# Gate and up of ten of eleven column blocks as 2x2 block products, half of them by seven products, in a two-block network on one core

## Chip, cores, metric

One NeuronCore of a Trainium2 chip runs the whole forward pass. The metric is the device time of one execution in microseconds (us).

## What is computed

Two blocks over 256 tokens of width 2048, in float32. The first block has two layers; each adds a mixer and then a feed-forward. The change concerns the feed-forward, twice in the program:

```
def swiglu(hn, w_gate, w_up, w_down):
    return (jax.nn.silu(hn @ w_gate) * (hn @ w_up)) @ w_down
...
h = h + swiglu(rms_norm(h, ffn_norm[i]), ffn_w_gate[i], ffn_w_up[i], ffn_w_down[i])
```

`w_gate` and `w_up` are 2048 x 5632, `w_down` is 5632 x 2048, each with its own values for each layer.

## The kernel before

**Tiles.** Tokens are two tiles of 128 (`t`), the width is 16 k tiles of 128 (`KT`), and 5632 is 44 k tiles or 11 column blocks of 512 (`NPAIR`). `plan` (L118) lays the program out as a list of blocks, a product of all tokens with 512 columns of one matrix each. A layer's feed-forward is gate 0, up 0, gate 1, up 1, ... up 10, then four `resid` blocks of `down` with 44 k tiles.

**Split products.** Activations and weights are kept as a high part (float32r) and the rest: `xh`, `xl` for x, `fh`, `fl` for the hidden features, `w_hi`, `w_lo` for the weights. Each product is three matmuls (L1110 to L1112): high x high, high x low, low x high. TensorE loads a 128x128 tile of the activations and streams 512 weight columns.

**The stream of weights.** SyncE loads two k tiles (512 KB) at a time into `raw`, a ring of four (L526). ScalarE casts each k tile to `w_hi` (L763), VectorE subtracts it from `raw` to give `w_lo` (L1653), TensorE multiplies. `w_hi` and `w_lo` are rings of eight k tiles (`RING`), so both engines may run up to eight tiles ahead. Every engine follows the same list of blocks (`run_blocks`, L419, where columns 1 to 10 of a feed-forward are a hardware loop) in its own `stream`, and does the rest of the work in hooks at fixed k tiles: `after(p, k, blk)` for the block before, `during(blk, k)` for this one.

**Around gate and up.** Two PSUM banks of each block alternate with two of the next (`acc`, L352). After gate, ScalarE writes silu(gate) to `gs` (L620). After up, VectorE multiplies it in (L1417, `hb`) and transposes 32x32 blocks (L1422, back into `gs`). GpSimd puts these blocks in place with 16 copies of 32x256 (`place`, L1868, copies at L1872) into `f_feat`. ScalarE rounds that to `fh` (L625) and VectorE subtracts to `fl` (L1427). `place_all` (L1887) is GpSimd's loop over the eleven columns. The same placing serves other blocks (`place_rows`, L1875).

**Other lines named below.** L1390 adds a finished block to `h`. L1911 is a GpSimd multiplication in the attention, 128x1024. L1788 is a VectorE operation there that reads PSUM. L1703 is a VectorE multiplication with both inputs in SBUF.

## Time and profile before

| | |
|---|---|
| three runs | 2630.94, 2634.95, 2635.56 us, median 2634.95 |
| span of the profiled execution (its own time is not given) | 2632.1 us |
| gating of the eleven columns (L1417) | layer 0: from 520.9 to 956.6 us; the last of layer 1 at 1950.8 us |
| instructions | 35044 |

The span runs from the first to the last instruction. An engine's busy time counts its work and not its waits. A VectorE, ScalarE or GpSimd record lasts from the start of an operation to its end, with any wait for a shared resource in it; matmul records overlap, so the distance from one to the next is what a matmul costs.

### The profile page before, as it was taken

The numbers are of one execution on the slowest core, as the hardware profiler recorded it, in microseconds if no ns is written. First come the engines' busy times: TensorE is split into PE (matmuls) and PEld (weight loads), VectorE is DVE, ScalarE is ACT, GpSimd is POOL, SyncE is SP. The second block draws the span as 40 slices with busy tenths as digits, with TensorE's granted clock in tenths as the row PEclk, the third lists the DMA queues.
The fourth block names the chain that finished last, engine by engine and source line by source line (L and its number), as shares of the span: only waits on it lengthen the run. The fifth ranks groups of instructions, "written<-read, shape, count | busy, mean of one in ns | idle before, by whom it ended". The sixth has DMA issues, their size and how long they took to land.

```text
span 2632.1 us, 35044 instructions
## 1 busy us (share of the span) xinstructions
PE 2596.2 (99%) x12057; PEld 2150.5 (82%) x12057; DVE 1615.9 (61%) x2553; ACT 1268.6 (48%) x2393; POOL 413.7 (16%) x632
## 2 busy tenths in 40 slices
PE   9999989999999999999999999999999999999998
PEld 7778877888888888888788888888888888888876
DVE  6876756665555555555566665656565555575666
ACT  6544345544444444445455545454544444444443
POOL 1000011021222221110033131313131112120000
PEclk9999999999999999999999999999999999999999
DMA  7553225666666665566555656566656555656564
GB/s 225 176 153 104 73 96 143 186 198 190 197 188 200 186 208 195 193 193 223 178 169 192 205 180 206 182 201 187 196 192 200 194 194 151 182 175 181 177 235 155
DMA packets 251411, 477.47 MB, mean 181 GB/s; under 512 B 19336, under 2 KB 23168, under 8 KB 250656
## 3 DMA queue, kind: packets, MB, share of 16 engines
q1 hardware_dynamic: 246064, 467.92, 56.8%
q10 hardware_dynamic: 4656, 7.15, 0.8%
q8 instruction: 68, 1.11, 0.2%
q0 software_dynamic: 576, 0.90, 0.1%
q14 instruction: 47, 0.39, 0.0%
HBM read 473.82 MB, written 2.10 MB: 181 GB/s over the span
## 4 chain that ended last, share of the span: by engine, by line
PE 91%; DVE 5%; ACT 1%; issue 1%; DMA 0%; ACTq 0%; SPq 0%; POOL 0%; DVEq 0%
PE ps L1110 28%; PE ps L1112 28%; PE ps L1111 28%; DVE gs L1335 1%; DVE w_lo L1653 1%; PE ps L1175 1%; PE ps L876 1%; PE ps L1161 1%; ACT w_hi L763 1%; DVE gs L1333 0%; ACT e_s L858 0%; PE ps L1165 0%; PE ps L1096 0%; PE ps L1094 0%; PE ps L1095 0%
## 5 line engine op out<-in xcount | busy, mean ns | idle before, releaser
L1653 DVE TENSOR_TENSOR w_lo<-raw,w_hi 128x512 fp32r<-128x512 f32 (+1 forms) x1776 | 1205.9, 717 | 721.1 <-ACT w_hi L763 718.1
L763 ACT CAST w_hi<-raw 128x512 fp32r<-128x512 f32 (+1 forms) x1776 | 1027.9, 620 | 723.6 <-PE ps L1112 493.2
L1110 PE MATMUL ps<-w_hi,xh 128*128 128x512 f32 (+1 forms) x2464 | 969.7, 394 | 7.7 <-DVE w_lo L1653 6.8
L1112 PE MATMUL ps<-w_hi,xl 128*128 128x512 f32 (+1 forms) x2464 | 957.4, 389 | 0.0
L1111 PE MATMUL ps<-w_lo,xh 128*128 128x512 f32 (+1 forms) x2464 | 956.7, 388 | 0.0
L1110 PEld LDWEIGHTS ps<-w_hi,xh 128*128 128x128 f32 x2464 | 463.7, 188 | 106.7 <-DVE w_lo L1653 15.5
L1112 PEld LDWEIGHTS ps<-w_hi,xl 128*128 128x128 f32 x2464 | 463.3, 188 | 96.1
L1111 PEld LDWEIGHTS ps<-w_lo,xh 128*128 128x128 f32 x2464 | 463.8, 188 | 90.7
L1110 PE MATMUL ps<-w_hi,fh 128*128 128x512 f32 x1056 | 414.5, 393 | 3.5 <-DVE w_lo L1653 3.5
L1111 PE MATMUL ps<-w_lo,fh 128*128 128x512 f32 x1056 | 411.4, 390 | 0.0
L1112 PE MATMUL ps<-w_hi,fl 128*128 128x512 f32 x1056 | 411.4, 390 | 0.0
L1872 POOL COPY extra<-gs 32x256 f32<-32x256 f32 x352 | 221.1, 628 | 744.0 <-DVE gs L1422 730.3
L1110 PEld LDWEIGHTS ps<-w_hi,fh 128*128 128x128 f32 x1056 | 198.5, 188 | 48.9 <-issue 8.8
L1112 PEld LDWEIGHTS ps<-w_hi,fl 128*128 128x128 f32 x1056 | 198.5, 188 | 41.8
L1111 PEld LDWEIGHTS ps<-w_lo,fh 128*128 128x128 f32 x1056 | 198.6, 188 | 40.4
L1872 POOL COPY extra<-hb 32x256 f32<-32x256 f32 x176 | 110.4, 628 | 413.3 <-DVE hb L1551 406.4
L1845 POOL TENSOR_TENSOR stat<-stat 128x2 f32<-128x2 f32 (+2 forms) x10 | 12.2, 1221 | 759.3 <-DVE stat L1822 272.0
L1417 DVE SCALAR_TENSOR_TENSOR hb<-ps,stat,gs 128x512 f32<-128x512 f32 x44 | 31.0, 747 | 93.8 <-PE ps L1112 93.8
L620 ACT ACTIVATE gs<-ps,stat 128x512 f32<-128x512 f32 x44 | 27.9, 685 | 84.5 <-PE ps L1112 84.5
L625 ACT CAST fh<-extra 128x512 f32 (+1 forms) x44 | 25.2, 619 | 68.8 <-POOL extra L1872 68.8
L556 ACT ACTIVATE gs<-h 128x512 f32<-128x512 f32 x40 | 25.3, 632 | 64.2 <-DVE h L1390 63.7
L1390 DVE TENSOR_TENSOR h<-ps,h 128x512 f32<-128x512 f32 x40 | 25.7, 685 | 48.5 <-PE ps L1112 48.5
(302 smaller groups left out, 1123.8 us busy)
## 6 DMA issues: line engine op xcount, KB each, us to landing
raw<-in_ffn_w_gate SPq DMA_DIRECT2D x176, 512.0 KB, 4.5
raw<-in_ffn_w_up SPq DMA_DIRECT2D x176, 512.0 KB, 4.5
raw<-in_ffn_w_down SPq DMA_DIRECT2D x176, 512.0 KB, 4.4
raw<-in_w_in SPq DMA_DIRECT2D x112, 512.0 KB, 4.1
raw<-in_even_w_in SPq DMA_DIRECT2D x80, 512.0 KB, 3.6
raw<-in_odd_w_in SPq DMA_DIRECT2D x64, 512.0 KB, 4.4
raw<-in_odd_w_out SPq DMA_DIRECT2D x32, 512.0 KB, 4.6
raw<-in_w_out SPq DMA_DIRECT2D x32, 512.0 KB, 4.8
```

The lines of the kernel that those rows point to most:

```text
L620: act.activation(gs[:, t, :], acc(p, t), ACT.Silu, scale=rstd[:, p.norm, t:t + 1]).then_inc(evac_act, 1)
L763: act.copy(w_tile(w_hi, w2_hi, blk, k), raw[:, slot, kk, 0:blk.width]).then_inc(hi_ready, 1)
L876: ins = pe.transpose(halves(bank + c)[:, kk, P * t:P * (t + 1)], rows(t, 2 * c + kk), ident)
L1110: pe.matmul(acc(blk, t), hi_x[:, blk.kt0 + k, tok], hi_w, start=(k == 0), stop=False)
L1111: pe.matmul(acc(blk, t), hi_x[:, blk.kt0 + k, tok], lo_w, start=False, stop=False)
L1112: ins = pe.matmul(acc(blk, t), lo_x[:, blk.kt0 + k, tok], hi_w, start=False, stop=(k == blk.nk - 1))
L1161: ins = pe.matmul(quarters(y_bank(lv) + half)[:, i, :], dL[:, hd, :], dE[:, hd, :], start=True, stop=True)
L1175: ins = pe.matmul(quarters(e_bank(lv) + half)[:, i, :], dD[:, hd, :], dY[:, hd, :], start=True, stop=True)
L1335: ins = STT(dst[:, lag:SEQ], src[:, 0:SEQ - lag], w, dst[:, lag:SEQ], ALU.mult, ALU.add)
L1417: STT(hb[:, t, :], acc(p, t), rstd[:, p.norm, t:t + 1], gs[:, t, :], ALU.mult, ALU.mult).then_inc(evac_dve, 1)
L1653: TT(w_tile(w_lo, w2_lo, blk, k), raw[:, slot, kk, 0:w], w_tile(w_hi, w2_hi, blk, k).bitcast(F32), ALU.subtract).then_inc(lo_ready, 1)
L1872: ins = gp.tensor_copy(dst[32 * c:32 * c + 32, :, :, q, :], blocks_of[32 * q:32 * q + 32, :, :, c, :])
```

## The change

Gate and up of column 0 stay as they are. Each later column becomes one `Super` ("sb"): gate and up together, in eight steps of two k tiles. With x as 2x2 blocks (token tile by k tile) and the weights as 2x2 blocks (k tile by gate or up), a plain step makes 8 block products, 24 matmuls. Steps 0, 2, 4 and 6 are "seven" steps: 7 block products, 21 matmuls. An entry column (the first of a third, `entry`) has a plain step 0, so three seven steps.

- The seven products go to PSUM banks M1, M6, M5, M7 and C11, C21, C12; the plain steps to C11, C21, C12, C22. All eight banks are in use. After M1 to M7 are done (step 6), ScalarE copies M1 to `hb` and VectorE's `combine` makes three sums of them in `comb`. After step 7 `c_out` adds these to the four C banks (three in the next column's step 0, one in its step 1), and silu and `gate_super` follow.
- Seven products need sums of blocks. Sums of x are made once for a layer: GpSimd adds `xh` and `xl` and forms four sums (five operations, the first of 2048 elements), ScalarE and VectorE split them in the up block of column 0. Sums of weights are made in each seven step: GpSimd, four dependent additions of 128x512 on `raw` (one in place in `raw`) into `sums`; ScalarE casts them to `we_hi` (128x1536), VectorE subtracts to `we_lo`.
- Weights are cast and subtracted two k tiles at once (128x1024). Raw buffers are three, of one step each (gate and up, 1 MB).
- The columns come in thirds of 3, 4 and 4; after each third `down` is applied to its k tiles ("dh", for the last third "resid"), and four more column blocks are added to `h` for each of the first two thirds. `fh` and `fl` hold a third. The last column of a third is turned by TensorE at the start of `dh`; every other column is placed by GpSimd as before, in two halves, behind the sums of steps 2 and 4 of the next column.
- The hardware loop is gone: all columns are written out. Some semaphores are merged (loads of constants and rows at the start and the end).

The core of the diff:

```
+THIRDS = ((0, 3), (3, 7), (7, 11))
+PLACED = NPAIR - len(THIRDS)
+NSB = NPAIR - 1
...
+        self.steps = [Step(i, i % 2 == 0 and not (entry and i == 0)) for i in range(KT // 2)]
+        self.first_seven = 2 if entry else 0
...
+        for third, (lo, hi) in enumerate(THIRDS):
+            begin = max(lo, 1)
+            for i in range(begin, hi):
+                out.append(Super(n, i, gate, up, i == begin, i == hi - 1, third))
+            out.extend(Block("resid" if hi == NPAIR else "dh", j, [(down, BLK * j, BLK, 0)], BLK, nk=4 * (hi - lo),
+                             lhs="f", kt0=4 * lo, lk0=0, third=3 * n + third) for j in range(4))
...
+                step.q, step.d, step.uses = q, q % 3, q // 3
+                step.g0, step.mm0 = groups, mms
+                step.raw_waits = {u for u in raw_user[2 * step.d:2 * step.d + 2] if u}
+                set_a = step.i % 2 == 0
+                step.at = 0 if set_a else 4
+                pair_slots = ((0, 1), (2, 3)) if set_a else ((4, 5), (6, 7))
+                step.slot_waits = [slot_user.get(p[0]) or ("mm_done", k - 7 + p[1]) for p in pair_slots]
+                if step.seven:
+                    step.ext_wait = ext_user
+                    step.n7 = n_seven
+                    n_seven += 1
+                    slot_user[0], slot_user[2] = ("sw_mm", mms + 1), ("sw_mm", mms + 3)
+                    ext_user = mms + 2
+                    groups, mms = groups + 3, mms + 3
+                else:
+                    slot_user[pair_slots[0][0]], slot_user[pair_slots[1][0]] = ("sw_mm", mms + 1), ("sw_mm", mms + 2)
+                    groups, mms = groups + 2, mms + 2
+                step.g1 = groups
...
+                for step in sb.steps:
+                    for name, n_done in sorted(step.raw_waits):
+                        sp.wait_ge(counted[name], n_done)
+                    if step.d == 2:
+                        sp.wait_ge(sx_sum, 5 * sb.n + 5)
+                    rows = slice(2 * step.i, 2 * step.i + 2)
+                    sp.dma_start(raw_pair(step, 0), sb.w_gate[:, rows, sb.cols]).then_inc(s_raw[step.d], 16)
...
+                    act.wait_ge(s_raw[step.d], 32 * (step.uses + 1))
+                    for c in range(2):
+                        name, n_done = step.slot_waits[c]
+                        act.wait_ge(counted[name], n_done)
+                        if c == 1 and step.seven:
+                            act.wait_ge(sw_sum, 4 * step.n7 + 2)
+                        act.copy(w_hi[:, step.at + 2 * c:step.at + 2 * c + 2, :], raw_pair(step, c)).then_inc(sw_hi, 1)
+                        if c == 0 and step.i == 1 and p.kind == "sb":
+                            silu_super(p)
+                    if step.seven:
+                        act.wait_ge(sw_sum, 4 * step.n7 + 4)
+                        if step.ext_wait:
+                            act.wait_ge(sw_mm, step.ext_wait)
+                        act.copy(we_hi[:, :, :], sums[:, :, :]).then_inc(sw_hi, 1)
...
+                act.wait_ge(m_ready, sb.at + 1)
+                act.wait_ge(f_turned, 2 * sb.n_placed)
+                act.copy(hb[:, 0, :], ps[:, M1, :]).then_inc(m1_copied, 1)
...
+                if blk.third is not None:
+                    sb = blk.prev
+                    if k % 2 == 0 and k >= sb.f0:
+                        pe.wait_ge(pt_read, sb.t0 + (k - sb.f0) // 2 + 1)
+                    elif k % 2 == 0:
+                        pe.wait_ge(f_low, 2 * sb.n_placed - (sb.f0 - k) // 2 + 1)
...
+            def three(bank, x, hi_w, lo_w, start, stop):
+
+                hi, lo = x
+                pe.matmul(ps[:, bank, :], hi, hi_w, start=start, stop=False)
+                pe.matmul(ps[:, bank, :], hi, lo_w, start=False, stop=False)
+                return pe.matmul(ps[:, bank, :], lo, hi_w, start=False, stop=stop)
...
+                    if step.seven:
+                        first, final = step.i == sb.first_seven, step.i == 6
+                        if first and after_super:
+                            pe.wait_ge(m_free, sb.at)
+                        if first and not after_super:
+                            pe.wait_ge(evac_act, sb.std.n_act)
+                            pe.wait_ge(evac_dve, sb.std.n_dve)
+                            pe.wait_ge(sx_lo, sb.n + 1)
+                        pe.wait_ge(sw_lo, step.g0 + 1)
+                        three(M1, x_parts(k, 0), w_hi[:, 0, :], w_lo[:, 0, :], first, final)
+                        pe.wait_ge(sw_lo, step.g0 + 2)
+                        three(M5, s_parts(step, 0), w_hi[:, 2, :], w_lo[:, 2, :], first, final)
+                        pe.wait_ge(sw_lo, step.g0 + 3)
+                        three(M7, s_parts(step, 2), we_hi[:, 0, :], we_lo[:, 0, :], first, final)
+                        ins = three(M6, s_parts(step, 1), we_hi[:, 1, :], we_lo[:, 1, :], first, final)
+                        if final:
+                            ins.then_inc(m_ready, 1)
+                        fresh = step.i == 0
+                        if fresh:
+                            pe.wait_ge(c_free, 4 * sb.at - 3)
+                        three(C11, x_parts(k + 1, 0), w_hi[:, 1, :], w_lo[:, 1, :], fresh, False).then_inc(sw_mm, 1)
+                        if fresh:
+                            pe.wait_ge(c_free, 4 * sb.at - 2)
+                        three(C21, x_parts(k + 1, 1), we_hi[:, 2, :], we_lo[:, 2, :], fresh, False).then_inc(sw_mm, 1)
+                        if fresh:
+                            pe.wait_ge(c_free, 4 * sb.at - 1)
+                        three(C12, s_parts(step, 3), w_hi[:, 3, :], w_lo[:, 3, :], fresh, False).then_inc(sw_mm, 1)
+                        continue
...
+            def combine(sb):
+
+                dve.wait_ge(m1_copied, sb.at + 1)
+                u2, ua_ub, ub = comb[:, 2, :], comb[:, 0:2, :], comb[:, 1, :]
+                link(TT(u2, hb[:, 0, :], ps[:, M6, :], ALU.subtract))
+                link(TT(ua_ub, ps[:, M5:M7 + 1, :], each(u2, 2), ALU.add))
+                TT(comb[:, 2, :], ps[:, M5, :], ub, ALU.add).then_inc(m_free, 1)
...
+                dst, bank, with_, op = ((gs[:, 0, :], C11, hb[:, 0, :], ALU.add),
+                                        (gs[:, 1, :], C21, comb[:, 1, :], ALU.add),
+                                        (comb[:, 0, :], C12, comb[:, 0, :], ALU.subtract),
+                                        (comb[:, 2, :], C22, comb[:, 2, :], ALU.subtract))[c]
+                TT(dst, ps[:, bank, :], with_, op).then_inc(c_free, 1)
...
+                    STT(hb[:, t, :], comb[:, 2 * t, :], rstd[:, sb.norm, t:t + 1], gs[:, t, :], ALU.mult,
+                        ALU.mult).then_inc(evac_dve, 1)
...
+                for step in sb.steps:
+                    for c in range(2):
+                        dve.wait_ge(sw_hi, step.g0 + c + 1)
+                        at = step.at + 2 * c
+                        TT(w_lo[:, at:at + 2, :], raw_pair(step, c), w_hi[:, at:at + 2, :].bitcast(F32),
+                           ALU.subtract).then_inc(sw_lo, 1)
+                        if c == 0 and step.i == 1 and after_super:
+                            c_out(p, 3)
+                    if step.seven:
+                        dve.wait_ge(sw_hi, step.g0 + 3)
+                        TT(we_lo[:, :, :], sums[:, :, :], we_hi[:, :, :].bitcast(F32), ALU.subtract).then_inc(sw_lo, 1)
+                    if after_super:
+                        if step.i == 0:
+                            for c in range(3):
+                                c_out(p, c)
+                        if step.i == 1:
+                            gate_super(p)
+                        if step.i == 2:
+                            dve.wait_ge(evac_dve, p.n_dve)
+                            for t in range(NT):
+                                dve.transpose(gs[:, t, :], hb[:, t, :]).then_inc(f_turned, 1)
...
+            def sums_of_w(step):
+
+                gp.wait_ge(s_raw[step.d], 32 * (step.uses + 1))
+                if lo_of_sums[0]:
+                    gp.wait_ge(sw_lo, lo_of_sums[0])
+                lo_of_sums[0] = step.g0 + 3
+                (g0, g1), (u0, u1) = [[raw_pair(step, c)[:, kk, :] for kk in range(2)] for c in range(2)]
+                n = 4 * step.n7
+                gp.tensor_tensor(sums[:, 0, :], u0, u1, ALU.add).then_inc(sw_sum, 1)
+                gp.wait_ge(sw_sum, n + 1)
+                gp.tensor_tensor(u0, g0, u0, ALU.add).then_inc(sw_sum, 1)
+                gp.wait_ge(sw_sum, n + 2)
+                gp.tensor_tensor(sums[:, 1, :], u0, u1, ALU.add).then_inc(sw_sum, 1)
+                gp.wait_ge(sw_sum, n + 3)
+                gp.tensor_tensor(sums[:, 2, :], sums[:, 1, :], g1, ALU.add).then_inc(sw_sum, 1)
...
+            def feed_forward(n):
+
+                sums_of_x(n)
+                for sb in supers[NSB * n:NSB * (n + 1)]:
+                    p = sb.prev
+                    for step in sb.steps:
+                        if step.seven:
+                            sums_of_w(step)
+                        if p.kind in ("sb", "up") and step.i in (2, 4):
+                            if step.i == 2:
+                                gp.wait_ge(f_turned, 2 * p.n_placed + 2)
+                                if p.n_placed:
+                                    gp.wait_ge(f_low, 2 * p.n_placed)
+                                if p is ups[1]:
+                                    gp.wait_ge(x_low, 2 * p.n_s)
+                            gp.wait_ge(sw_sum, 4 * step.n7 + 4)
+                            place(f_feat_of, f_blocks, range(step.i - 2, step.i)).then_inc(f_placed, 1)
+                            gp.wait_ge(f_placed, 2 * p.n_placed + step.i // 2)
```

## Rows read from the trace of the kernel before

**Rows 1.** The page: busy us of each engine, share of the span, instructions.
```profile
PE 2596.2 (99%) x12057; PEld 2150.5 (82%) x12057; DVE 1615.9 (61%) x2553; ACT 1268.6 (48%) x2393; POOL 413.7 (16%) x632
```

**Rows 2.** The page's costliest groups: out<-in, count | busy us, mean ns | idle before.
```profile
L1110 PE MATMUL ps<-w_hi,xh 128*128 128x512 f32 (+1 forms) x2464 | 969.7, 394 | 7.7 <-DVE w_lo L1653 6.8
L1112 PE MATMUL ps<-w_hi,xl 128*128 128x512 f32 (+1 forms) x2464 | 957.4, 389 | 0.0
```

**Rows 3.** Timeline of VectorE, first, second and tenth gating of layer 0.
```profile
520.93 1.41 DVE L1417 SCALAR_TENSOR_TENSOR hb<-ps,stat,gs 128x512 f32<-128x512 f32 x2 [4.27 <-PE ps L1112]
564.45 1.41 DVE L1417 SCALAR_TENSOR_TENSOR hb<-ps,stat,gs 128x512 f32<-128x512 f32 x2 [4.27 <-PE ps L1112]
...
912.61 1.41 DVE L1417 SCALAR_TENSOR_TENSOR hb<-ps,stat,gs 128x512 f32<-128x512 f32 x2 [4.26 <-PE ps L1112]
```

**Rows 4.** Chain that ended last, pieces of VectorE: start us, us, what.
```profile
217.86 1.80 DVE w_lo L1653 x3
...
288.26 1.14 DVE qkv L1703
```

**Rows 5.** ScalarE's casts, in the chain and by shape.
```profile
412.58 1.03 ACT w_hi L763 x2
...
L763 ACT CAST w_hi<-raw 128x512 fp32r<-128x512 f32 x1760 | 1021.9, 622 | 721.9 <-PE ps L1112 493.2 <-DMA raw<-in_ffn_w_gate 64.6 <-DMA raw<-in_ffn_w_down 38.9
...
L763 ACT CAST w_hi<-raw 128x272 fp32r<-128x272 f32 x16 | 6.0, 431 | 1.7 <-DMA raw<-in_even_w_in 1.7
```

**Rows 6.** GpSimd's copies (min/median/max ns), and one placement beside VectorE.
```profile
L1872 POOL COPY kT<-hb x32: 390/396/3493, 2220.4 to 2325.5; 32x256 f32<-32x256 f32 x32
...
524.22 10.63 POOL L1872 COPY extra<-gs 32x256 f32<-32x256 f32 x16 [36.84 <-DVE gs L1422]
...
524.07 7.08 DVE L1653 TENSOR_TENSOR w_lo<-raw,w_hi 128x512 fp32r<-128x512 f32 x9
```

**Rows 7.** GpSimd's six L1911 (first, last two) and VectorE around them.
```profile
374.88 2.23 POOL L1911 TENSOR_TENSOR e_s<-e_s,e_stat 128x1024 f32<-128x1024 f32 x1 [30.23 <-DVE e_stat L1808]
...
406.99 2.25 POOL L1911 TENSOR_TENSOR e_s<-e_s,e_stat 128x1024 f32<-128x1024 f32 x1 [4.84 <-DVE e_stat L1808]
414.18 2.25 POOL L1911 TENSOR_TENSOR e_s<-e_s,e_stat 128x1024 f32<-128x1024 f32 x1 [4.94 <-DVE e_stat L1808]
...
374.71 0.64 DVE L1653 TENSOR_TENSOR w_lo<-raw,w_hi 128x512 fp32r<-128x512 f32 x1
...
406.82 0.66 DVE L1653 TENSOR_TENSOR w_lo<-raw,w_hi 128x512 fp32r<-128x512 f32 x1
407.40 1.22 DVE L1788 SCALAR_TENSOR_TENSOR e_s<-ps,consts_sb 128x1024 f32<-128x1024 f32 x1
...
414.01 0.66 DVE L1653 TENSOR_TENSOR w_lo<-raw,w_hi 128x512 fp32r<-128x512 f32 x1
415.12 1.85 DVE L1653 TENSOR_TENSOR w_lo<-raw,w_hi 128x512 fp32r<-128x512 f32 x1 [0.45 <-ACT w_hi L763]
```

**Rows 8.** Issues of DMAs: count, KB of each, median us to landing.
```profile
raw<-in_ffn_w_gate SPq DMA_DIRECT2D x176, 512.0 KB, 4.5
raw<-in_ffn_w_up SPq DMA_DIRECT2D x176, 512.0 KB, 4.5
```

**Rows 9.** TensorE: stretch, busy (count), granted clock, DMA share, GB/s; then its timeline.
```profile
375.00:378.00 3.00, 1.11 (x7) 0.91 0.41 135
378.00:381.00 3.00, 3.00 (x11) 0.52 0.10 40
...
377.17 1.74 PE L1266 MATMUL ps<-consts_sb,e_s 128*128 128x128 f32 x8 [1.89 <-POOL e_s L1911]
378.56 0.78 PE L1110 MATMUL ps<-w_hi,fh 128*128 128x512 f32 x1
...
380.84 0.41 PE L1112 MATMUL ps<-w_hi,fl 128*128 128x512 f32 x1
381.18 1.13 PE L1240 MATMUL ps<-kTa,qaT 64*128 64x256 f32 x8
```

More of the change, by code:

```diff
@@ L161, in plan @@
     ends = []
-    for b, blk in enumerate(out):
+    q = groups = mms = n_sb = n_seven = placed = 0
+    raw_user = [None] * 6
+    slot_user = {}
+    ext_user = 0
+    for at, blk in enumerate(out):
+        blk.prev = out[at - 1] if at else None
+        if blk.kind == "sb":
+            blk.at, blk.std = n_sb, std
+            blk.seven0 = n_seven
+            for step in blk.steps:
+                step.q, step.d, step.uses = q, q % 3, q // 3
[16 more added lines that the diff above has]
+                step.g1 = groups
+                raw_user[2 * step.d] = raw_user[2 * step.d + 1] = ("sw_lo", groups)
+                q += 1
+            blk.mm_end = mms
+            blk.n_placed = placed
+            blk.placed = not blk.last
+            placed += blk.placed
+            n_sb += 1
+            blk.n_x, blk.norm = n_x, norm
+            n_act += NT
+            n_dve += NT
+            blk.n_act, blk.n_dve = n_act, n_dve
+            blk.t0, blk.h0 = t, s
+            t += 2 * blk.last
+            s += 2 * blk.last
+            continue
+        std = blk
         if blk.kind == "half" and blk.j == 0:
@@ L959, in after @@
                     turn(rows_of(h, BLK * p.j), p.t0)
+                if p.kind == "sb" and k == 4:
+                    pe.wait_ge(evac_dve, p.n_dve)
+                    turn(rows_of(hb), p.t0)
                 if p.kind == "ch" and k == 3:
@@ L1373, in after @@
                          conv_done, j % 2 == 1)
[L1374 removed]
+                pp = p.prev
                 if pp is not None and pp.kind == "conv" and pp.j < 4:
```

329 lines of the change are left out of this document (212 added, 117 removed).

## The prediction, made before the changed kernel was run

> **What bounds the kernel now.** The busy line comes first: TensorE is busy 99% of the span, VectorE 61%, ScalarE 48%, GpSimd 16% [rows 1]. The reader is to see one full engine and three with room. The costliest groups say what fills it: the three products of a split (L1110 to L1112) [rows 2]. The bursts of L1417 close one gate/up column each. They come 43.52 us apart from the first to the tenth of a layer's eleven [rows 3], and a column holds 192 products (16 k tiles, 2 token tiles, gate and up, 3 products): 0.2267 us for each. TensorE hardly waits there. So fewer products shorten the kernel as long as the others keep up, and the question is what they have to do in the shorter time.
>
> **Gain.** A pair of k tiles costs 24 products now, 21 as seven. A column that follows another (14 of them, "later" below) has four such steps, an entry column (6) three: 14 x 12 + 6 x 9 = 222 products, 222 x 0.2267 = 50.3 us. TensorE alone would need 4.76 us for a seven step, 5.44 for a plain one, 10.2 for both, 40.8 for a later column, 41.5 for an entry.
>
> **Prices of the rest.** VectorE: a subtraction of 512 starts 0.60 after the one before, one of 1024 takes 1.14 [rows 4], so 1536 takes about 1.67 (estimate: 0.53 more for 512). ScalarE: a cast of 512 follows after 0.52, and 272 to 512 elements add 0.19 to its duration [rows 5], so about 1.0 for 1024, 1.4 for 1536 (estimates). GpSimd copy of 32x256: 0.39 at its fastest [rows 6].
>
> No row shows a GpSimd addition of 128x512. The nearest is L1911, 128x1024, 2.25 us [rows 7]: half is 1.12, the upper end. The lower: each of its six runs began 0.16 to 0.17 us after a w_lo subtraction of 0.64 to 0.66; if it first waited for that one's end, it worked some 1.77, half 0.89. I take 1.0, between them, and 0.05 to 0.1 for a hand-over. The Trainium skill (GPSIMD Engine Reference, section 3.1) gives 4497 ns for a two-input addition of 2048 and the same cost for each element, hence 1.12 as an estimate; by that the sum below would be 25 us higher. It is not needed for the rest.
>
> **The shared resource.** While L1911 ran at 414.18, a w_lo subtraction issued at 415.12 took 1.85 instead of 0.69 and ended 0.54 after GpSimd. VectorE work that reads PSUM (L1788, from 407.40) kept its 1.22 beside L1911 [rows 7]. The other direction: 16 placement copies took 10.63 us beside VectorE against 16 x 0.39 = 6.3, and nine subtractions 7.08 against 5.4 [rows 6]. So a VectorE operation with both inputs in SBUF and a GpSimd operation exclude each other and take turns; a copy between two subtractions adds 7.08 / 9 - 0.60 = 0.19, and I take 0.25. All of `w_lo`, `we_lo`, `fl` and the gating have both inputs in SBUF. So do the new sums.
>
> **The loop.** `sums` is one buffer: GpSimd starts the sums of the next seven step only when `we_lo` of this one is done. Then come four dependent additions, ScalarE's `we_hi`, VectorE's `we_lo`. I follow one later column from one `we_lo` end to the next, with turns taken in order of arrival; lo0 and lo1 are the two subtractions of a step.
>
> Steps 0 to 2: three outputs from PSUM 1.85 (two additions run beside them), wait for the second 0.3, lo0 1.15, fourth output 0.6, wait for the third 0.4, lo1 1.1, fourth addition 1.0, gating 1.2, lo0 and lo1 2.3, `we_lo` 1.65: 11.55.
> Steps 2 to 4: transposes 1.2, lo0 1.1, copy 0.25, lo1 1.1, copy 0.25, lo0 1.1, six copies 2.35, three additions 3.35, lo1 1.1, the fourth 1.0, `we_hi` 1.5, `we_lo` 1.7: 16.0. GpSimd reaches these sums only behind half of the placement, and that waits for the transposes.
> Steps 4 to 6: copies and two subtractions 3.05, lo0 1.25, three additions 3.2, lo1 1.1, the fourth 1.0, `we_hi` 1.5, `we_lo` 1.7: 12.8.
> Steps 6 to 0: `fl` twice and two additions 3.1, lo0 1.1, addition 1.0, lo1 1.15, combine 2.55 (last addition and `we_hi` beside it), lo0, lo1, `we_lo` 3.95: 12.85.
>
> Sum 53.2 us for a later column, against 40.8 of TensorE and 43.5 before. TensorE waits ahead of M7 in every stretch; VectorE and GpSimd in turn are the bound.
>
> **The thirds.** An entry column behind `dh` has no placement and its sums run ahead of the cast. Its slots come free with the plain step 0, at 5.4 us; a cast of 1.0, `we_hi` 1.4 and `we_lo` 1.7 bring step 2's `we_lo` to 9.6, and M7 follows at 10.9 + 1.36 = 12.2. TensorE bounds this column. The first later column's M7 of step 2 stands at 41.5 + 10.2 + 1.36 = 53.0; two more columns at 53.2, then 16.0 + 12.8 to M7 of step 6, and 9.7 to the end (15 products 3.4, a plain step 5.4, its wait 0.9): 197.9 us for four columns, before 174.1, so +23.8. The third of two columns has placement in its entry (behind `up`): `we_lo` of step 2 at 9.6, then 16.0 + 12.8 + 12.85 + 11.55 + 38.5 = 101.3, before 87.0: +14.3. A layer: 14.3 + 2 x 23.8 = 61.9; two layers: **+124 us**, the 50.3 of gain already in it.
>
> **Edits at nothing.** The sums over x (some 9 us of GpSimd) lie in the gate and up blocks of column 0, where VectorE needs 0.60 of every 1.36 us; without that cover, up to 5 us twice. Sixteen more additions to h for a layer (0.60 each) lie under `down` in the same way. The six changes into `dh` and into an entry cost 0 to 2 us each: nothing in the sum, 24 us at the upper end. Transfers are as many as before and land in 4.5 us [rows 8]; three steps of raw buffer stand against a loop of 11 us. Shared semaphores at the start and end, and loops written out: nothing, by the same rows of TensorE.
>
> The profiled execution's span is 2632.1 us; its own time isn't among those given, and the three runs are 2630.94 to 2635.56, median 2634.95, so 2.85 above the span. 2632.1 + 124 + 2.85 = **2759 us**. A measurement of this kernel can tell about 0.2% (5 us) from no change.
>
> **Ends.** Between the late `we_lo` ends there are 26 stretches a layer, each with four additions: 0.89 instead of 1.0 gives 23 less, 1.12 gives 25 more. If the fourth addition goes before lo1 wherever both wait, each stretch is 1.1 shorter: 57 less. So 2679 to 2808 with the changes of block.
>
> **Rivals.** *Additions don't hold VectorE up* (faster). For it: only one subtraction in the trace is seen held by L1911. Against it: the copies, which take turns with the subtractions over 10 us. Then only the chain of steps 2 to 4 is long: 1.2 + 8 x 0.39 + 4.3 (the additions with their hand-overs) + 1.5 + 1.7 = 11.8 against 10.2, some 1.5 late in 16 columns: 24 of the 50.3 lost, 2609 us. It decides where a 1024 subtraction keeps 1.15 beside a sum.
>
> *The two pack without gaps* (no change): data phases alone, 0.53 for 512 on VectorE and 0.25 for a copy. VectorE 16 x 1.07 + 4 x 1.6 + 4 x 0.53 = 25.6, GpSimd 16 x 0.89 + 16 x 0.25 = 18.2: 43.8 for a later column against 43.5, while entries save 2: 2632.1 + 4 - 12 + 2.85 = 2627; with 1.0 for an addition 2652. Against it: sums and `we_hi` stand in one chain, where the resource lies idle.
>
> *TensorE's clock falls as well* (slower still). After a wait of 1.89 us the granted clock was 0.52 in the next 3 us, near the lower level of 1.2 GHz, and six products took 2.62 instead of 1.36 us [rows 9]: 1.3 us lost. The waits above are 2 to 6 us, three or so in each of 16 columns; as TensorE isn't the bound there, I put a good half on the path: +35, 2794.
>
> **How the numbers follow.** The forecast has 0.68, since both halves of the exclusion stand in rows; additions that hold nobody up 0.12; packing 0.08; the clock 0.12. Faster: 0.12 and a third of packing, 0.15. Same: the rest of packing, 0.05. Slower 0.80. The range leaves out the first rival and some of the second below (0.14) and little above: 2640 to 2815.
>
> **What would show it.** Right: fewer products by 222 and as many weight loads less; waits of TensorE on the subtraction of `we_lo`, longest in step 4; 1024 subtractions of 2 us and more beside GpSimd's additions; some 53 us between transposes of later columns and 41.5 for entries. Wrong: TensorE still 98% busy in the feed-forward, or later columns at 41 to 43 us. That would overthrow the taking of turns. An addition of 1.3 us or more would put the time above the range.

## The result and the profile after

The changed kernel takes 2832.38 us (median of 4 runs, 2832.22 to 2833.15) against 2632.94 of the kernel before in the same comparison: a ratio of 1.0755, 95% interval 1.0742 to 1.0768. That is slower, as forecast, but 73 us above the forecast of 2759 and 17 above the range. The span of the profiled execution is 2830.4 us, before 2632.1.

The busy line of the page after the change, to be read against [rows 1]:

```profile
PE 2634.0 (93%) x11883; PEld 2128.1 (75%) x11883; DVE 1935.2 (68%) x2469; ACT 1334.0 (47%) x2169; POOL 933.1 (33%) x842
```

TensorE works 38 us longer on fewer products and is no longer full: 174 fewer records, which are the 222 products less 48 more transposes of 128x128 (L1009 on `hb`, 128 instead of 80; their mean is 0.27 us, pipelined). No engine stands at 99%. So the bound is a wait, and the list of TensorE's waits names it (columns: who waited for whom: us in total, times, longest):

```profile
PE ps L1261 <- DVE we_lo L1906: 100.7, 65, 3.5
PE ps L1261 <- DVE w_lo L1900: 58.5, 64, 2.8
```

L1261 is the first product of a block product, L1900 and L1906 are VectorE's subtractions for the blocks and for their sums. Next come the durations line by line: the four additions, then the two subtractions (columns: count: minimum/median/maximum ns, first and last start; shapes).

```profile
L2184 POOL TENSOR_TENSOR sums<-raw x74: 1270/1298/2151, 522.0 to 2280.8; 128x512 f32<-128x512 f32 x74
L2186 POOL TENSOR_TENSOR raw<-raw x74: 1275/1295/2304, 523.4 to 2282.2; 128x512 f32<-128x512 f32 x74
L2188 POOL TENSOR_TENSOR sums<-raw x74: 1262/2152/2381, 525.6 to 2283.5; 128x512 f32<-128x512 f32 x74
L2190 POOL TENSOR_TENSOR sums<-sums,raw x74: 1291/2150/2274, 528.1 to 2285.8; 128x512 f32<-128x512 f32 x74
...
L1900 DVE TENSOR_TENSOR w_lo<-raw,w_hi x320: 1171/1409/2325, 516.3 to 2293.5; 128x1024 fp32r<-128x1024 f32 x160
L1906 DVE TENSOR_TENSOR we_lo<-sums,we_hi x74: 1740/1759/1835, 531.8 to 2289.5; 128x1536 fp32r<-128x1536 f32 x74
```

The minimum is what an addition costs by itself: 1.26 to 1.29 us (the first two have medians of 1.30), not 1.0. The median of the last two, 2.15, is an addition that first stood behind a subtraction; the subtractions range from 1.17 to 2.33 for the same reason. An entry column behind `dh` shows the pattern in its purest form, since no placement or gating disturbs it. This is the first of the four such entries and the slowest: VectorE, GpSimd, ScalarE and TensorE from 707 to 722 us (timeline: start us, us, engine and line, count, idle before).

```profile
707.27 1.76 DVE L1906 TENSOR_TENSOR we_lo<-sums,we_hi 128x1536 fp32r<-128x1536 f32 x1 [2.70 <-ACT we_hi L894]
708.94 3.46 DVE L1900 TENSOR_TENSOR w_lo<-raw,w_hi 128x1024 fp32r<-128x1024 f32 x2
712.61 4.26 DVE L1900 TENSOR_TENSOR w_lo<-raw,w_hi 128x1024 fp32r<-128x1024 f32 x2 [0.21 <-ACT w_hi L887]
719.56 1.76 DVE L1906 TENSOR_TENSOR we_lo<-sums,we_hi 128x1536 fp32r<-128x1536 f32 x1 [2.69 <-ACT we_hi L894]
...
709.17 2.15 POOL L2184 TENSOR_TENSOR sums<-raw 128x512 f32<-128x512 f32 x1 [3.45 <-DVE we_lo L1906]
711.39 2.15 POOL L2186 TENSOR_TENSOR raw<-raw 128x512 f32<-128x512 f32 x1
713.63 2.15 POOL L2188 TENSOR_TENSOR sums<-raw 128x512 f32<-128x512 f32 x1
715.86 2.15 POOL L2190 TENSOR_TENSOR sums<-sums,raw 128x512 f32<-128x512 f32 x1
...
718.05 1.48 ACT L894 CAST we_hi<-sums 128x1536 fp32r<-128x1536 f32 x1 [3.36 <-POOL sums L2190]
...
721.37 0.50 PE L1261 MATMUL ps<-we_hi,s_hi_x 128*128 128x512 f32 x1 [1.78 <-DVE we_lo L1906]
```

Read it as a ring: `we_lo` ends, four additions follow 2.22 to 2.24 us apart, each in step with one subtraction, then `we_hi`, then the next `we_lo`. From one `we_lo` to the next are 12.29 us; TensorE's two steps need 10.2, and it stands still for 1.78 us before the next M7. In the other three entries the same two stretches are 11.43 to 12.29 us. Where the ring runs the longest, in later columns, the gatings of VectorE, which were 43.52 us apart [rows 3], stand 56.69 apart:

```profile
751.23 2.44 DVE L1889 SCALAR_TENSOR_TENSOR hb<-comb,stat,gs 128x512 f32<-128x512 f32 x2
...
807.92 2.43 DVE L1889 SCALAR_TENSOR_TENSOR hb<-comb,stat,gs 128x512 f32<-128x512 f32 x2
```

### The profile page after: what moved, and what is told of

Read it like the earlier page. It is cut to its first block and busy times, and to the rows that moved or that the text cites. A ratio compares the mean times of both kernels' runs of the same rounds, so it can differ in the third digit from the quotient of the medians.

```text
span 2830.4 us, 31883 instructions
## 1 busy us (share of the span) xinstructions
PE 2634.0 (93%) x11883; PEld 2128.1 (75%) x11883; DVE 1935.2 (68%) x2469; ACT 1334.0 (47%) x2169; POOL 933.1 (33%) x842
## 5 line engine op out<-in xcount | busy, mean ns | idle before, releaser
L1855 DVE TENSOR_TENSOR w_lo<-raw,w_hi 128x512 fp32r<-128x512 f32 (+1 forms) x1136 | 767.8, 719 | 348.4 <-ACT w_hi L861 344.9
L861 ACT CAST w_hi<-raw 128x512 fp32r<-128x512 f32 (+1 forms) x1136 | 645.5, 619 | 366.6 <-PE ps L1250 199.5
L1900 DVE TENSOR_TENSOR w_lo<-raw,w_hi 128x1024 fp32r<-128x1024 f32 x320 | 494.5, 1571 | 203.3 <-ACT w_hi L887 201.9
L887 ACT CAST w_hi<-raw 128x1024 fp32r<-128x1024 f32 x320 | 328.8, 1048 | 355.0 <-PE ps L1263 188.3
L1248 PE MATMUL ps<-w_hi,xh 128*128 128x512 f32 (+1 forms) x1184 | 472.4, 399 | 7.9 <-DVE w_lo L1855 7.0
L1250 PE MATMUL ps<-w_hi,xl 128*128 128x512 f32 (+1 forms) x1184 | 459.9, 388 | 0.0
L1249 PE MATMUL ps<-w_lo,xh 128*128 128x512 f32 (+1 forms) x1184 | 459.3, 388 | 0.0
L1261 PE MATMUL ps<-w_hi,xh 128*128 128x512 f32 x836 | 334.1, 400 | 14.1 <-DVE w_lo L1900 14.1
L1262 PE MATMUL ps<-w_lo,xh 128*128 128x512 f32 x836 | 328.9, 393 | 0.0
L1263 PE MATMUL ps<-w_hi,xl 128*128 128x512 f32 x836 | 328.6, 393 | 0.0
L1249 PEld LDWEIGHTS ps<-w_lo,xh 128*128 128x128 f32 x1184 | 223.7, 189 | 40.8
```

The lines of the kernel that those rows point to most:

```text
L861: act.copy(w_tile(w_hi, w2_hi, blk, k), raw[:, slot, kk, 0:blk.width]).then_inc(hi_ready, 1)
L887: act.copy(w_hi[:, step.at + 2 * c:step.at + 2 * c + 2, :], raw_pair(step, c)).then_inc(sw_hi, 1)
L1248: pe.matmul(acc(blk, t), hi_x[:, blk.lk0 + k, tok], hi_w, start=(k == 0), stop=False)
L1249: pe.matmul(acc(blk, t), hi_x[:, blk.lk0 + k, tok], lo_w, start=False, stop=False)
L1250: ins = pe.matmul(acc(blk, t), lo_x[:, blk.lk0 + k, tok], hi_w, start=False, stop=(k == blk.nk - 1))
L1261: pe.matmul(ps[:, bank, :], hi, hi_w, start=start, stop=False)
```

## The experiments

The questions were: do the additions explain the whole loss; is it their length in the chain, or that they take turns with VectorE; is the working right once its price of an addition is right; and what would be a kernel that keeps some of the gain. This table is worked out from their timelines: the interval between gatings of a later column (as above), and the first two distances between `we_lo` ends in the first entry column behind `dh`.

```
kernel                          us median   later column   entry, two stretches
before                            2632.9       43.52            -
changed                           2832.4       56.69          12.29, 12.29
sums of 8 columns                 2605.1       41.98          10.20, 10.20
fills in place of additions       2671.8       45.97          10.20, 10.20
sums of 384 columns               2755.6       52.60          10.06, 10.11
copies in place of additions      2761.8       53.08          10.41, 10.43
subtractions of 512               2811.7       56.27          10.87, 10.88
two buffers for the sums          2818.8       56.22           8.41, 12.19
placement of 4 elements           2770.6       52.50          12.29, 11.41
two steps of seven                2643.8       45.28            -
sums on VectorE                   2675.5       47.12           9.00,  9.58
two sums on each                  2765.4       53.40          10.01, 10.12
two sevens, sums on VectorE       2616.5       42.16            -
three sevens, sums on VectorE     2616.7       42.75            -
two, entry three, on VectorE      2616.3       42.16            -
```

(The expectations below give 49 to 49.8 us for an entry column in two places. That is the interval that closes a third, misread; the entry's own number is the last column here.)

**The additions as a whole: sums of 8 columns.**

```diff
-  gp.tensor_tensor(sums[:, 0, :], u0, u1, ALU.add).then_inc(sw_sum, 1)
+  e = slice(0, 8)
...
+      gp.tensor_tensor(sums[:, 0, e], u0[:, e], u1[:, e], ALU.add).then_inc(sw_sum, 1)
```

and the other three in the same way. What `...` leaves out is a fill of the whole buffer, in the first step of seven of each layer.

> Left out of the computation: every addition of weight blocks works on 8 of its 512 columns (the first step of each layer fills the buffer instead), so the fourth-to-seventh block products get wrong weights; the waits, the chain of four, the casts and the subtractions all stay. Theory T (GpSimd's operations and VectorE's subtractions of two SBUF operands take turns, and an addition costs 1.3 us alone): a short addition holds nobody up, later columns come back to TensorE's 40.8 to 42.5 us, 2585 to 2605 us. Rival L (the chain of dependent steps from the raw blocks to the low part is too long, whatever the additions weigh): the chain keeps ScalarE's cast and VectorE's subtraction, some 3.2 us plus hand-overs, and loses 4 additions of 1.3 to 2.1: it too would predict about 2600; this run only prices the additions as a whole. Rival C (the clock falls because TensorE does a different pattern of products, not because it waits): the products stay the same, so the clock would stay at 0.976 and the time above 2650.

Measured 2605.11 us, ratio 0.9895 (0.9878 to 0.9911). One of the short additions and the subtraction, each by its line:

```profile
L2192 POOL TENSOR_TENSOR sums<-raw x74: 201/202/1086, 520.7 to 2057.2; 128x8 f32<-128x8 f32 x74
...
L1900 DVE TENSOR_TENSOR w_lo<-raw,w_hi x320: 1186/1224/1428, 513.2 to 2063.7; 128x1024 fp32r<-128x1024 f32 x160
```

The subtraction has no long tail any more, and the clock is 0.998 again with the same 11883 products, so the third reading (the pattern of products lowers the clock) falls. The full width of the additions accounts for 2832.4 - 2605.1 = 227 us; without it the change is worth 30 us against the 2635.03 of before in that comparison. The other two readings are not told apart by this run; the next two do that.

**Length without reads: fills in place of additions.** Four fills, `i` from 0 to 3, each waiting for the one before.

```diff
-  gp.tensor_tensor(sums[:, 0, :], u0, u1, ALU.add).then_inc(sw_sum, 1)
...
+  gp.memset(sums[:, i % 2:i % 2 + 2, :], 0.5).then_inc(sw_sum, 1)
```

> Left out of the computation: in place of the four additions GpSimd fills 1024 elements of the sums' buffer with a constant four times, each behind the one before it; nothing is read from SBUF by them. Theory T in the form that it is GpSimd's reads that take turns with VectorE: the subtractions of 1024 go back to 1.15 to 1.25 us and, if a fill takes 0.6 to 1.3 us, the time is 2590 to 2680. Theory T in the form that any GpSimd operation in SBUF holds VectorE off: subtractions of 1.8 to 2.3 us beside the fills, as in the changed kernel, and 2750 to 2830. Rival L: fills of 1.1 us or more give the same chain and the same 2800 to 2830 with subtractions that are not held up.

Measured 2671.78 us, ratio 1.0141 (1.0124 to 1.0158).

```profile
L2187 POOL MEMSET sums<- x296: 951/956/967, 521.8 to 2128.2; 128x1024 f32 x148
...
L1900 DVE TENSOR_TENSOR w_lo<-raw,w_hi x320: 1183/1225/1432, 516.7 to 2134.8; 128x1024 fp32r<-128x1024 f32 x160
```

All 296 fills lie within 16 ns of one another, and no subtraction is held up. GpSimd at work in SBUF is no hindrance to VectorE as long as it only writes.

**The prediction's price: sums of 384 columns.** The same edit as the first, with `e = slice(0, 384)`.

> Left out of the computation: every addition of weight blocks works on 384 of its 512 columns (the first step of each layer fills the buffer instead). 512 columns took 1.30 us alone and 8 columns 0.20, so 384 should take 1.02, close to the 1.0 that the prediction assumed: this run asks whether the rest of its working holds at that price. The prediction's loop: 53.2 us between gatings of later columns, entry columns bound by TensorE (first to second gating behind an entry about 41.5), 2759 to 2765 us. Theory P (the sum of the work with SBUF operands on VectorE and GpSimd): 16 additions 0.28 shorter, 56.7 - 4.5 = 52.2 between gatings; in entry columns 4 additions, 4 subtractions and a low part to each pair of steps still need more than TensorE's 10.2, so entries fall only from 49.8 to 45 or 46; about 2832 - 20 x 4.4 = 2745 us.

Measured 2755.63 us, ratio 1.0469 (1.0453 to 1.0485).

```profile
L2190 POOL TENSOR_TENSOR raw<-raw x74: 1003/1018/2087, 519.4 to 2203.5; 128x384 f32<-128x384 f32 x74
...
L1900 DVE TENSOR_TENSOR w_lo<-raw,w_hi x320: 1173/1409/2090, 513.2 to 2213.9; 128x1024 fp32r<-128x1024 f32 x160
```

This run does two things. Beside the fills it isolates the turns: 1.02 instead of 0.96 us in the same chain of four, 0.06 x 296 = 18 us at the very most, yet 2755.6 - 2671.8 = 84 us more, and the subtractions again reach 2.1 us. And it tests the working at its own price: 2755.6 against 2759. The stretches of super columns (from the first to the last of their products) are 101.35 and 100.69 us for two columns (predicted 101.3) and 196.2 to 196.6 for four (predicted 197.9). In the later columns the four distances between `we_lo` ends are 11.34, 15.15, 13.6 to 14.0 and 12.47 us (predicted 11.55, 16.0, 12.8, 12.85); in an entry behind `dh` 10.06 and 10.11, TensorE's own 10.2, as predicted. Theory P had the later column at 52.2 (52.6) but the entries wrong. The entry's ring opens because a shorter addition falls out of step with the subtractions: of its four additions only two wait (GpSimd's timeline, the same place as above).

```profile
695.42 1.87 POOL L2188 TENSOR_TENSOR sums<-raw 128x384 f32<-128x384 f32 x1 [3.46 <-DVE we_lo L1906]
697.37 1.88 POOL L2190 TENSOR_TENSOR raw<-raw 128x384 f32<-128x384 f32 x1
699.34 1.01 POOL L2192 TENSOR_TENSOR sums<-raw 128x384 f32<-128x384 f32 x1
700.43 1.02 POOL L2194 TENSOR_TENSOR sums<-sums,raw 128x384 f32<-128x384 f32 x1
```

So the 227 us fall into three parts, each the difference of two runs: 67 for four operations in a chain that take 0.96 us each instead of 0.20 (2605.1 to 2671.8), 84 for the turns at about 1.0 us, up to 18 of them possibly length (to 2755.6), and 77 for the 0.28 us that an addition of 512 columns costs above one of 384 (to 2832.4). The third part is longer chain and longer turns together, not separated; 0.28 x 296 = 83, so it is about what 296 longer additions in one row would cost.

**One read instead of two: copies in place of additions.** The fills become `gp.tensor_copy(sums[:, i % 2:i % 2 + 2, :], raw_pair(step, 0))`.

> Left out of the computation: in place of the four additions GpSimd copies 1024 elements of the raw gate block to the sums' buffer four times, each behind the one before it: one read and one write for each element instead of two reads and one write for half as many. Theory T: the copies hold the subtractions up like the additions do (single subtractions of 1.8 to 2.4 us), and the time lies between 2700 and 2850 according to what a copy of 1024 costs. If only operations with two operands take turns, the subtractions stay near 1.2 us and the time depends on the chain alone: 2600 to 2750.

Measured 2761.82 us, ratio 1.0483 (1.0465 to 1.0500).

```profile
L2187 POOL COPY sums<-raw x296: 1037/1375/2133, 522.8 to 2217.2; 128x1024 f32<-128x1024 f32 x148
...
L1900 DVE TENSOR_TENSOR w_lo<-raw,w_hi x320: 1175/1356/2112, 517.4 to 2224.7; 128x1024 fp32r<-128x1024 f32 x160
```

One read is enough: 1.04 us alone, up to 2.1 beside a subtraction. Copies of 1.04 cost the kernel what additions of 1.02 cost it, 6 us apart. What counts is how long GpSimd reads, not how many operands.

**The grain of a turn: subtractions of 512.** Each `w_lo` subtraction of 1024 becomes two of 512 with one signal.

> The whole computation stays; each subtraction of 1024 elements in the gate and up blocks becomes two of 512 with one signal behind the second. Theory T: an addition that comes while a subtraction runs waits for at most 0.6 us instead of 1.2, but VectorE pays about 0.1 us more for each subtraction and may be held off twice: 2760 to 2820. If the taking of turns has no such grain (they share the port element by element): 2832 to 2860. Rival L: 2832 to 2850, since the chain keeps its length.

Measured 2811.67 us, ratio 1.0675 (1.0657 to 1.0693): inside theory T's range. The last addition:

```profile
L2192 POOL TENSOR_TENSOR sums<-sums,raw x74: 1589/1617/1843, 527.2 to 2264.2; 128x512 f32<-128x512 f32 x74
```

Its median falls from 2.15 to 1.62: it waits for one piece of 512 instead of 1024. In entries the ring shortens from 12.29 to 10.87; in later columns almost nothing is won (56.27). VectorE is busy 108 us longer over the whole run (2043.2 against 1935.2); more starts and a second giving way are the likely reasons, not separated here.

**Two buffers for the sums.** The second lies in the area of the sums of x, free by then, and GpSimd no longer waits for the `we_lo` of the step before.

> The whole computation stays; the sums get a second buffer, so GpSimd may start the sums of the next step of seven as soon as its raw blocks have landed, not only when the low part of the last sums is done. Theory T (the turns of GpSimd and VectorE are the bound): a later column needs VectorE 25.6 us, GpSimd 16 additions of 1.30 and 16 copies of 0.39, 27 us, in turn: 50 to 53 us against 56.7, and entry columns fall back to TensorE's 41.5 (from 49): 2832 - 14 x 5 - 6 x 8 = about 2715, between 2680 and 2770. Rival L (one chain at a time is too long): with two buffers the chain of one step runs beside the other's, and later columns fall to 41 to 44: 2590 to 2640.

Measured 2818.83 us, ratio 1.0705 (1.0687 to 1.0723). Both expectations fell: the single buffer, which the prediction's loop went round, costs only 14 us. In an entry the first stretch falls to 8.41 us, since the sums of the next step run ahead, but the one behind it is 12.19 again, and later columns keep 56.22. The additions start earlier, and VectorE's busy time, with its waits for GpSimd, is the same 1935.2 us as in the change. Adding up what can't overlap was the reading that I formed from this (theory P): for a later column 16 subtractions x 1.14, 4 x 1.7, 16 additions x 1.30, 16 copies x 0.39, gating 1.4 and `fl` 1.3 give 54.8 us (54.7 in the expectations), close to the 56.2 and 56.7 measured. That is a sum that fits and no proof that the ring is full at every moment; it also missed the entries of the run with 384 columns, above. By the same prices a later column comes to 48.5 us without the placement's copies and to 41.0 with two steps of seven; the next two runs measure 52.50 and 45.28. So in these runs the sum is a lower bound, and waits in the chain come on top of it.

**Without the placement's copies.** They move 4 elements instead of 256, `place(..., small=True)`.

> Left out of the computation: the 16 copies that place a column's turned blocks move 4 elements each instead of 32 partitions of 256, so the feature blocks behind it are mostly stale. The additions and all waits stay. Theory T: copies of 0.39 us each, with the turns that VectorE waits, vanish from the two stretches of steps 2 to 4 and 4 to 6 (17.1 and 13.9 us in the changed kernel): 4 to 6 us less for each of 16 columns, 2735 to 2770. Rival L: only the copies ahead of the sums lie on the chain, 8 of them a column, some 3 us: 2780 to 2800.

Measured 2770.58 us, ratio 1.0524 (1.0507 to 1.0542): at the upper end of theory T (0.6 above it), 4.2 us for each later column. The entry behind `dh` has no placement and keeps its first 12.29.

**Half as many steps of seven.** `sevens = (4,) if entry else (0, 4)`, all copies behind the sums of step 4.

> The whole computation stays; only steps 0 and 4 of a later column and step 4 of an entry column use seven products, the others eight: 34 steps of seven instead of 74, 102 products fewer than the kernel before, worth 102 x 0.2267 = 23.1 us. All 16 placement copies of a column run behind the sums of step 4. Theory T: VectorE 16 x 1.15 + 2 x 1.67 + outputs and gating some 7, GpSimd 8 x 1.3 + 16 x 0.39 = 16.6, together some 37 us, below TensorE's 42.2 for a later column, so TensorE bounds again: 2612 to 2625 us, faster than both kernels. Rival: one chain still arrives late once a column (1 to 2 us each, 20 columns, with the clock's fall behind it): 2635 to 2670.

Measured 2643.84 us, ratio 1.0044 (1.0027 to 1.0061): the rival was right, no gain. The terms of the expectation make 45 us and not the 37 that it states (28.7 for VectorE, 16.6 for GpSimd), so theory T itself had them above TensorE's 42.2; the column measured 45.28. One later column by engine (stretch, busy us and count of PE, PEld, DVE, ACT and POOL, clock, DMA share, GB/s), and the copies in it:

```profile
762.24:807.63 45.39, 43.62 (x188) 34.57 (x187) 37.51 (x33) 22.02 (x24) 26.70 (x24) 1.00 0.54 185
...
776.26 12.01 POOL L2141 COPY extra<-gs 32x256 f32<-32x256 f32 x16 [0.16 <-POOL sums L2191]
788.51 1.29 POOL L2185 TENSOR_TENSOR sums<-raw 128x512 f32<-128x512 f32 x1 [0.24 <-POOL extra L2141]
```

No engine is full there: TensorE is busy 43.62 of 45.39 us, VectorE 37.51. GpSimd begins the next sums only when 12 us of copies are done, so a chain of dependent work is left; how much of the 3.1 us above TensorE's 42.2 it makes was not tried.

**All sums on VectorE.** The four additions move to VectorE, behind the subtractions of the step before; GpSimd keeps only the placement.

```diff
-  gp.tensor_tensor(sums[:, 0, :], u0, u1, ALU.add).then_inc(sw_sum, 1)
+  dve.tensor_tensor(sums[:, 0, :], u0, u1, ALU.add).then_inc(sw_sum, 1)
...
+  if step.i < 7 and sb.steps[step.i + 1].seven:
+      sums_of_w(sb.steps[step.i + 1])
```

> The whole computation stays; VectorE does the four additions of each step of seven, GpSimd none of them. Theory T (each engine alone pays far less than the two in turns): an addition of 512 on VectorE is 0.6 us, 16 of them 9.6 a column on top of 25.6 to 28 of subtractions, outputs and gating, and copies of GpSimd 16 x 0.25 in turns: 41 to 48 us for a later column, 2640 to 2700. If it is the length of the chain that costs and not the turns, the sums still stand in order behind the subtractions on one engine: 2750 to 2830.

Measured 2675.52 us, ratio 1.0161 (1.0144 to 1.0178): 157 us less than the change, with the same products.

```profile
L1904 DVE TENSOR_TENSOR raw<-raw x74: 691/693/773, 525.9 to 2126.3; 128x512 f32<-128x512 f32 x74
...
771.87:818.98 47.11, 42.83 (x182) 33.12 (x181) 46.63 (x50) 24.91 (x25) 16.91 (x16) 1.00 0.53 178
```

An addition takes 0.69 us there against 1.30, and GpSimd has only the copies left to take turns with. The reading of a chain that is too long (2750 to 2830) falls. A later column (second line, columns as before) still needs 47.1 us: VectorE, busy 46.63 of them, is the bound now.

**Two sums on each engine.** The first two on GpSimd, the last two on VectorE.

> The whole computation stays; four steps of seven as in the change, the first two additions of each on GpSimd, the last two on VectorE. Theory P: of the 16 additions of a later column 8 cost 0.69 instead of 1.30: 56.7 - 8 x 0.61 = 51.8 us for a later column, halfway between the changed kernel (56.7) and the one with all sums on VectorE (47.1), and about 2750 us. Rival L (the length of the chain): the chain crosses from GpSimd to VectorE once more and is no shorter than with all on GpSimd when VectorE is busy with subtractions as the sums become due: 55 to 57 us, 2800 to 2830.

Measured 2765.40 us, ratio 1.0504 (1.0488 to 1.0520); a later column 53.40. Both lie between the two readings, the time nearer to theory P's 2750 than to 2800. What the missing 1.6 us a column are (the crossing from engine to engine is one candidate) was not tried.

**Versions that keep some of the gain.** Two steps of seven (one in an entry) with the sums on VectorE; then one more such step in every column; then two in later columns and three in entries. The first line is against the changed kernel, the rest against the run before the last, with all sums on VectorE.

```diff
+  sevens = (4,) if entry else (0, 4)
...
-  combine(sb)
   if not sb.last:
       sums_of_w(supers[sb.at + 1].steps[0])
+  combine(sb)
```

> The whole computation stays; steps 0 and 4 of a later column and step 4 of an entry use seven products, VectorE does the additions, GpSimd only the placement, and the sums for the next column stand ahead of the combination. Theory P (the sum of everything that reads two SBUF operands on VectorE, and everything of GpSimd that reads SBUF, is what a column needs, 54.7 us plus hand-overs of 2 in the changed kernel's later column, measured 56.7): here subtractions 16 x 1.14 + 2 x 1.7, sums 8 x 0.69, gating 1.4, fl 1.4, copies 16 x 0.39, together 36 us, and VectorE with its transposes and outputs from PSUM some 39 to 40, both below TensorE's 42.2: TensorE bounds, later columns 42.2 to 43.0, and the time is that of before less 23.1 for the products plus up to 6 for 48 more transposes: 2612 to 2622 us. If the chain of dependent steps bounds as well: later columns at 44 to 45.3 as with two steps of seven on GpSimd, and 2635 to 2650.

> The whole computation stays; steps 0, 4 and 6 of a later column, 4 and 6 of an entry use seven products, the rest as in the run with two on VectorE. Theory P: one more step of seven costs VectorE 2.8 of sums and 1.7 of the low part, 43 to 45 us for a later column against TensorE's 41.5: VectorE bounds, later columns 43 to 45, entry columns 41 to 42, 2620 to 2645 us, no faster than with two. If VectorE's load can be hidden whole: 162 products fewer, 36.7 us, 2600 to 2606.

> The whole computation stays; like the run with two steps of seven on VectorE (2616.5 us), but an entry column uses seven products in steps 2, 4 and 6. Theory P: an entry behind dh has no outputs, gating or placement to do, VectorE needs some 18 + 3 x 4.5 = 32 us of 41: TensorE bounds and 12 more steps of seven save 36 x 0.2267 = 8.2 us: 2607 to 2611 us. If the entry's chain or the placement behind up bounds: 2613 to 2622.

Measured 2616.54 us, ratio 0.9938 (0.9924 to 0.9952); 2616.68, 0.9940 (0.9926 to 0.9953); 2616.34, 0.9934 (0.9920 to 0.9947). All three beat both kernels, the one before by 0.6% (small, but each interval lies below 1) and the changed one by 7.6%, and none beats the others. Two stretches by engine, the first with two steps of seven, the second with three:

```profile
757.00:800.00 43.00, 43.00 (x191) 35.59 (x191) 38.33 (x41) 23.12 (x25) 14.57 (x16) 1.00 0.59 198
```

```profile
756.00:798.00 42.00, 41.30 (x181) 33.55 (x180) 41.43 (x44) 23.77 (x24) 17.00 (x16) 1.00 0.59 201
```

With two, TensorE is busy without a gap and a later column takes 42.16 us, the 186 x 0.2267 = 42.17 of its products. With three, VectorE is busy 41.43 of 42, and the products saved come back as waits: later columns 42.75 where TensorE needs 41.5. The third version's expectation fell. Its entry behind `up` still has the placement, and there VectorE is full (the same columns):

```profile
530.00:552.00 22.00, 22.00 (x99) 18.22 (x98) 21.79 (x21) 12.12 (x12) 16.97 (x16) 1.00 0.56 191
```

The first gating of layer 0 comes 3.9 us later than in the version with two (571.25 against 567.40), which takes back what the entries behind `dh` save.

## Why the prediction was wrong

**The bound and the gain** were right. The products are 222 fewer, and with the additions out of the way TensorE comes back to 41.98 us for a later column (predicted for TensorE alone: 40.8), 2605 us in all: 30 of the 50.3 us that the products are worth.

**The step that failed is the price of an addition**: "I take 1.0, between them", with 1.12 as the upper end. It is 1.30. Three sizes show why: 0.20 us for 8 columns, 1.02 for 384, 1.30 for 512. That is a fixed 0.18 and 2.17 ns for a column. Half of a longer instruction leaves out half of the fixed part, so 1.12, half of L1911 [rows 7], was never an upper end; by itself it is nearer to a lower one. L1911 is also lighter than an addition of its size: 0.18 + 1024 x 0.00217 = 2.40 us against its 2.25. Half of the fixed part (0.09) and half of this difference (0.08) make up the step from 1.12 to 1.30. The second operand of L1911 is one value repeated for each block; whether that makes it cheaper was not tried. The lower end of 0.89 rested on the guess that L1911 had first waited for a subtraction; it pulled the value the wrong way. The Trainium skill (GPSIMD Engine Reference, section 3.1) gives 2.6 cycles per element for a two-input addition and lists dispatch and a join of the cores as separate terms. By its 4497 ns for 2048 elements a column costs 2.20 ns (an estimate), which agrees with the 2.17 of these runs; spread evenly, that figure gives 1.12 for 512 columns (an estimate too), and the runs show the fixed part that the even spread leaves out.

**What followed from it.** The prediction's own list of signs had it: an addition of 1.3 us or more "would put the time above the range". The six stretches of super columns, from the first to the last of their products, add up to 1063.6 us where the prediction had 994.2: 69 of the 73 us. A later column came to 56.69 us instead of 53.2: 3.5 x 14 = 49 of these 69. In the four entries behind `dh`, "TensorE bounds this column" failed too, but as a consequence: with additions of 1.02 us their first two stretches are 10.05 to 10.20 us, with 1.30 they are 11.43 to 12.29, together 14 us above 10.2. The other 6 lie in the two entries behind `up`, and 4 outside the stretches; neither was traced further.

Given its own price, the working gives the right total: 2755.6 against 2759, the later column 52.6 against 53.2. Some of that is luck. Of its four distances the first was 0.2 us too long, the second 0.85, the third about 1 too short, the fourth 0.4 too long, which cancels in part. And the loop that it was worked out along, with the single buffer of the sums at its head, is not what costs the time: a second buffer won 14 us and left a later column at 56.22.

**The turns**, the main reason for a loss, were right. The fills against the additions of 384 show it, and the copies show that reading, not the number of operands, decides. The prediction said that a two-operand operation of VectorE "and a GpSimd operation" exclude each other; that is too wide, since the fills hold nobody up. The Trainium skill (SBUF — State Buffer, section "Who interferes with whom") says it in the narrower form: a VectorE instruction with two SBUF inputs contends with a GpSimd instruction that reads SBUF, not with one that only writes. These runs agree: fills 951 to 967 ns beside subtractions, additions 1262 to 2381.

**The rivals.** That additions don't hold VectorE up gave 2609 us; fallen, by the same two runs. Packing without gaps gave 43.8 us for a later column; by measured durations the work that can't overlap is 54.8, so it falls first for its prices; that it left out gaps shows in the 52.50 measured against 48.5 without placement. The fall of the clock happened in part (0.976 on average against 0.998), and 80 us more of busy TensorE than with sums of 8 columns (2634.0 against 2554.2). How much of that lies on the path no run has separated. The mean clock was 0.998 with two steps of seven on VectorE and 0.971 with two buffers. It did not fall with every wait: with all sums on VectorE TensorE waited 54 us at L1261, never longer than 0.9 us at once, at a clock of 0.997; in the change it waited 159 us there, up to 3.5 at once, at 0.976.

**Edits at nothing** held, to within some 4 us: with additions of 8 columns 20 of the 50.3 us of gain are missing, and 14 later columns at 41.98 instead of 40.8 us are 16.5 of them.

## What to carry to other kernels

Before giving work to an idle engine, add up for one period everything that cannot run at the same time, across engines. Here GpSimd was 16% busy and VectorE 61%, and yet 54.8 us of their work could not overlap and had to fit into 40.8. Such a sum was a lower bound in these runs; chains between the engines come on top. When a price is taken from a longer instruction, treat the half as a lower end, since the fixed part doesn't halve, and let the range reach up from it. And if the price is in doubt, work out what the result would be at each end before settling: here 0.28 us on one instruction was worth 77 us.

## What the runs showed that was not expected

- GpSimd's fill of 128x1024 takes 0.956 us and neither waits nor makes VectorE's subtractions wait, while a copy of the same size takes 1.04 us alone and 2.13 at most.
- The engines lock in step: in the entry shown, at 1.30 us every addition waits for a subtraction (2.15 each), at 1.02 two of four do. 0.28 us less on four additions shortened the stretch by 2.2 us.
- An addition that costs 1.30 us on GpSimd takes 0.69 on VectorE, and four of them on the busier engine cost the kernel 157 us less than on the idle one.
